# Second mixer of a three-block network: six of the eight tiles at its head in the seven-product form, the token sums made earlier

## The chip, the cores and the metric

One core of a Trainium2 chip runs the whole program: TensorE (PE) for matmuls, VectorE (DVE), ScalarE (ACT) and GpSimd (POOL) for the rest, and SyncE (SP), whose queue issues the loads. The metric is the device time of one execution in microseconds (us); the kernel before has a median of 3561.53 us over three runs.

## The reference, cut to what matters

Three blocks follow each other on 512 tokens of width 1024, all in float32. The change lies in the second, whose mixer begins with one wide projection of the normalized tokens; a part of its columns, `xbc`, goes through a causal convolution of four taps and a silu, and is then cut into the values `xs` and the matrices B and C of a state-space scan.

```python
xn = rmsnorm_2(h, mix_norm_w[l])
proj = xn @ w_in[l]
g_a, g_b, za, z, xbc, dt_raw = jnp.split(proj, splits, axis=-1)
...
xbc = jax.nn.silu(causal_dwconv(xbc, conv_w, conv_b))
xs, Bm, Cm = jnp.split(xbc, [SSM_INNER, SSM_INNER + SSM_GROUPS * SSM_STATE], axis=-1)
...
dt = jax.nn.softplus(dt_raw.astype(jnp.float32) + dt_bias.astype(jnp.float32))
A = -jnp.exp(a_log.astype(jnp.float32))
y = ssd_scan(xs, dt, A, Bm, Cm) + d_skip[:, None] * xs
```

B and C are 512 columns each: eight tiles of 128 channels by 512 tokens. `xs` is sixteen tiles.

## The kernel before

All engines run one program written out by hand; semaphores order them, and each engine does its own instructions strictly in the order in which the code lists them. Weights come through a ring of four slots of 1 MB (256 columns by 1024 rows); `Product` is the plan of one weight matrix, `send` loads a slot when the one that used its place is done, and `WeightStream.run` sends the rest of a plan and the first slots of the next.

**Two forms of a product.** In the plain form (`tile_pe`, matmul at L2495) a tile of 128 channels takes eight matmuls of 512 tokens, one for each 128 rows of weights. In the seven-product form (class `Sevens`, matmul at L1092) the two tiles of one slot are made together: channels, rows and tokens are each cut in halves, and seven products of half size, each of four matmuls of 256 tokens, take the place of eight. The order of the products is 1, 2, 6, 5, 7, 3, 4. For this, POOL adds up weights for each slot (`sums_pool`, L1000 to L1006, four sums), and once for a mixer it adds up the halves of the tokens (`Halves.first_sums` L913 to L917, `last_sum` L922, which overwrites a part of the tokens). Product 6 waits for the first token sums and the weight sums, product 7 for the last token sum. DVE and ACT put the products together as they end: `one_act` copies the first, `three_into_dve`, `five_into_dve` and `all_into_dve` add up the rest.

**The head of the second mixer** (class `SecondMixer`). The row for dt, 32 channels, comes first (L2554, in `tensor`), on tokens not yet scaled; DVE then scales the eight token tiles (L341). PE goes on with the eight tiles of plan `bc` in the plain form, in three PSUM banks in turn. DVE meanwhile makes the decay times from dt in `times_dve`: L3143 to L3149, ACT's exponential and logarithm, L3151 to L3156 (a scan), and four L3159, all on 32 partitions. They end with the signal `ended`, for which PE waits in `times_pe` (L2618) behind the fourth of the eight tiles; `acum_ready`, just before, is what SyncE waits for to write the decay line to memory and read it back spread out. DVE convolves each tile from its bank (`convolve_dve`, L3177 and L3180), ACT makes the silu (`silu_act`, L2883). Behind the fourth tile DVE also takes the turned times out of PSUM (`by_token_dve`), and ACT makes two exponentials of them (`token_exps_act`).

**What follows.** The side work (`side_pe`) is the sixteen tiles of `xs` and the sixteen of the gated part in the seven-product form, in jobs of 28 matmuls. It is cut up and laid between other matmuls of PE by `side_until`, which goes on until so many matmuls are issued. First come four groups (`group_pe`, L2638): each waits for its C tile's silu, for ACT's copy of the group before (L2812) and DVE's mask of the group before (L3004). Then the sixteen pairs of heads (`turn_pe` L2651, `states_pe`, `outputs_pe`). The xs jobs are already convolved in the form that the change uses: the products are added up in the PSUM banks 4 and 5, ACT begins the tile with the last tap and the bias (`begin_act`, L2891), DVE adds the three other taps (`taps_dve`, L3127, six steps for two tiles), ACT makes the silu.

**POOL's order** is: wait for the scaled tiles and for `by_token`, the first token sums, `relative_pool(0)` (L2778), the weight sums of the first side slot, wait for the last `bc` tile, the last token sum, more weight sums.

Of the kernel before, what the change touches and what calls it, by code (L numbers as in the profile page):

```python
# [20 lines left out]
P = 128  # L21
# [2318 lines left out]
class SecondMixer:  # L2340

    ORDER = (("bc", 8),)
    ROOTS = (3, 5, 9, 11)
    DENSE = ("ssm_z", "gate_a2", "w_proj_a", "gate_b2", "w_proj_b", "w_out2")

    def __init__(self, K, d, tables, X, U, plans, sums, norm):
# [7 lines left out]
        banks, parts = (7, 2, 0, 1), [self.u_sums + 6 * T + i * HALF_BANK for i in range(4)]  # L2356
        self.side = Sevens(K, [plans[name] for name in ("xs", "gmlp_u", "gmlp_v")], banks, self.side_sums_at, parts, by_token=[plans["gmlp_v"]])
        self.dense = Sevens(K, [plans[name] for name in self.DENSE], banks, self.weight_sums_at, parts, self.made, self.side)
# [39 lines left out]
    def take_signals(self):  # L2398
        K = self.K
        self.s = {name: K.sems.take(n) for name, n in dict(  # L2400
            loaded=16 * 5, w_loaded=16, spatial_loaded=16 * 3, cleared=1,
            rates=1, folded=1, logs=1, acum_ready=1, ended=1, turned_times=1, by_token=1, token_exps=1, end_ready=1, line_stored=16,
            ab0=16 * 8, ab1=16 * 8, first=4, read0=3, read1=3, read2=2, begun=16, convolved=16, ready=24, grouped=4, copied=4, masked=4,
            turned=16, carried=16, states=16, stated=16, rel=16, aged_raw=16, decays=16, aged=16, weighted=16, out=16, summed=16,
            turned_w=1, w_ready=1, measured=1, rooted_v=1, offsets=1, centred=8, normed=8, mixed=8, biased=8, gated=8,
            z_open=8, opened=16, squares=16, added=12, gsummed=4, groot=4, scaled=16, a_open=8, b_open=8, merged=4, made=8,
            u_open=4, v_open=4, u_summed=2, a_summed=1, b_summed=4, out_summed=4).items()}
# [100 lines left out]
    def side_pe(self, pe):  # L2508
        for j in range(len(self.side.jobs)):
            for _ in self.side.job_pe(pe, j, self.u_side, self.first_side_pe if j == 0 else lambda pe, m, p: None):  # L2510
                yield 1
        for _ in self.job_pe(pe, "ssm_z", 0):
            yield 1

    def first_side_pe(self, pe, m, p):
        if m in (2, 5, 3) and p == 0:
            pe.wait_ge(*self.was_read({2: 5, 5: 6, 3: 7}[m]))
        if m in (6, 7) and p == 0:
            pe.wait_ge(*self.s["u_summed"](1 if m == 6 else 2))
# [25 lines left out]
    def tensor(self, pe):  # L2545
# [4 lines left out]
        for kt in range(KD):  # L2550
# [157 lines left out]
    def gpsimd(self, pool):  # L2708
# [83 lines left out]
    def scalar(self, act):  # L2792
# [21 lines left out]
        self.begin_act(act, 0)  # L2814
        self.xs_silu_act(act, 0)
        ends = self.job_ends(("one", "begin", "silu", "open"))
        for slot in range(3 * SSM_PAIRS):
# [3 lines left out]
            for at, kind, job in ends:  # L2821
                if at == slot and kind == "one":
                    G.one_act(act, job)
                elif at == slot and kind == "begin":
                    self.begin_act(act, job)
                elif at == slot and kind == "silu":
                    self.xs_silu_act(act, job)
                elif at == slot and kind == "open":
                    self.gelu_act(act, job - 8)
# [54 lines left out]

    def begin_act(self, act, j):

        S = self.s
        act.wait_ge(*self.side.read_all(j + 1))
        for i in range(2):
            t = 2 * j + i  # L2890
            act.activation(self.A(self.xs + t * T, T), self.raw(i), ACT.Identity, scale=self.V("ssm_conv_w_2")(3 * 24 + t),  # L2891
                           bias=self.V("ssm_conv_b_2")(t)).then_inc(S["begun"].h, 1)

    def xs_silu_act(self, act, j):
        for t in (2 * j, 2 * j + 1):
            x = self.A(self.xs + t * T, T)
            act.wait_ge(*self.s["convolved"](t + 1))
            act.activation(x, x, ACT.Silu).then_inc(self.s["ready"].h, 1)
# [88 lines left out]
    def vector(self, dve):  # L2987
# [3 lines left out]
        self.times_dve(dve, own)  # L2991
        for c in range(8):
            if c == 4:
                self.by_token_dve(dve, own)
            if c == 6:
                n = NT * SSM_HEADS
                dve.wait_ge(*S["token_exps"](1))
                dve.tensor_tensor(A(self.end_n, n), A(self.end_n, n), A(self.dt_n, n), ALU.mult).then_inc(S["end_ready"].h, 1)
            self.convolve_dve(dve, own, c)
        for g in range(SSM_GROUPS):  # L3000
# [97 lines left out]
    def side_dve(self, dve, own, kind, j):  # L3098
        G, B = self.side, self.K.bank
        if kind == "taps":  # L3100
            self.taps_dve(dve, own, j)
        elif j < 8:
# [4 lines left out]
            else:  # L3107
                G.all_into_dve(dve, j, by(self.K.ps[:, 4 * T + HALF_BANK:5 * T + HALF_BANK], HALF_BANK))
        else:
# [10 lines left out]

    def taps_dve(self, dve, own, j):
        for i in range(2):
            t = 2 * j + i
            x, raw = self.A(self.xs + t * T, T), self.raw(i)
            dve.wait_ge(*self.s["begun"](t + 1))
            for n in range(1, 4):
                step = dve.scalar_tensor_tensor(out=x[:, n:T], in0=raw[:, 0:T - n], scalar=self.V("ssm_conv_w_2")((3 - n) * 24 + t), in1=x[:, n:T],  # L3127
                                                op0=ALU.mult, op1=ALU.add)
# [1539 lines left out]
def plan_weights(K, d):  # L4668
# [240 lines left out]
```

## Time and profile before

| what | value |
|---|---|
| runs | 3559.13, 3561.53, 3562.15 us |
| span of the profiled execution | 3560.2 us |
| instructions | 46864 |
| PE busy | 3529.1 us (99%) |
| DVE busy | 1623.2 us (46%) |
| POOL busy | 1572.1 us (44%) |
| ACT busy | 769.7 us (22%) |
| head of the second mixer (first plain tile to the end of the first side job) | 1578 to 1652 us of the span |

The page gives for the profiled execution its span, from the first to the last instruction, and no other time. A timeline line is: start, duration, engine, line of the code, operation, output<-inputs, count, and in brackets the idle time of the engine before it and what ended that. The chip runs a float32 matmul as two records, so a plain tile is 16 records and a job 56. A record's end is modelled, and starts of matmuls that follow each other are the better measure of their time.

### The profile page before, as it was taken

Reading aid. Unit: us, or ns where it says so; the run is one execution under the profiler, and the core shown is the slowest. Engines: PE = TensorE matmul, PEld = TensorE weight load, DVE = VectorE, ACT = ScalarE, POOL = GpSimd, SP = SyncE. Lnnn points to the kernel's source line nnn. Section 1 sums busy time; section 2 is a strip of 40 time slices with the busy share of each in tenths; the row PEclk is TensorE's granted clock in tenths of the full one; section 3 lists DMA queues with packets and bytes.
Section 4 is the critical chain, followed back from the end, with each engine's and each line's share of the span. In section 5 each row is a group of like instructions: output and inputs, shape, how many; then the busy total and the mean of one; then the engine's idle time right before and its main releaser. Section 6 shows DMA issues by size and latency. Waiting matters only on the chain.

```text
span 3560.2 us, 46864 instructions
## 1 busy us (share of the span) xinstructions
PE 3529.1 (99%) x19401; PEld 2900.3 (81%) x19401; DVE 1623.2 (46%) x2576; ACT 769.7 (22%) x1397; POOL 1572.1 (44%) x1310
## 2 busy tenths in 40 slices
PE   8999999999999999999999999999999999999999
PEld 7888888678888888867888888888887558668888
DVE  3221222533336322136746633688622475358851
ACT  2000142332111100013434300100012455320000
POOL 4454312005445354527885664366640122036653
PEclk9999999999999999999999999999999999999999
DMA  4322333423332332232323222233223410033322
GB/s 138 83 83 86 85 67 72 78 60 54 83 72 85 90 86 83 86 102 83 107 95 101 83 84 94 83 83 93 79 89 104 83 36 6 6 83 88 90 82 73
DMA packets 370391, 286.37 MB, mean 80 GB/s; under 512 B 11283, under 2 KB 360083, under 8 KB 370180
## 3 DMA queue, kind: packets, MB, share of 16 engines
q1 hardware_dynamic: 367876, 279.44, 29.1%
q10 hardware_dynamic: 2304, 3.95, 0.3%
q8 instruction: 154, 2.52, 0.3%
q14 instruction: 57, 0.47, 0.0%
HBM read 280.64 MB, written 2.72 MB: 80 GB/s over the span
## 4 chain that ended last, share of the span: by engine, by line
PE 97%; DVE 1%; ACT 1%; issue 1%; POOL 0%; DMA 0%; SPq 0%; DVEq 0%; POOLq 0%; ACTq 0%
PE psum L618 44%; PE psum L1092 24%; PE psum L1058 3%; PE psum L3581 2%; PE psum L1780 2%; PE psum L1495 2%; PE psum L2495 2%; PE psum L4435 2%; PE psum L4166 1%; PE psum L587 1%; PE psum L3676 1%; PE psum L1766 1%; PE psum L3538 1%; PE psum L1745 1%; PE psum L1638 1%
## 5 line engine op out<-in xcount | busy, mean ns | idle before, releaser
L537 POOL TENSOR_TENSOR work<-weight_ring 128x512 f32<-128x512 f32 x132 | 163.5, 1238 | 894.0 <-PE psum L618 731.0
L618 PE MATMUL psum<-work 128*128 128x256 f32 (+1 forms) x2400 | 551.4, 381 | 0.0
L618 PEld LDWEIGHTS psum<-work 128*128 128x128 f32 x2400 | 456.0, 190 | 66.0
L618 PE MATMUL psum<-work,weight_ring 128*128 128x256 f32 (+1 forms) x2080 | 481.8, 381 | 0.0
L618 PE MATMUL psum<-normalized,weight_ring 128*128 128x256 f32 (+1 forms) x2016 | 468.4, 382 | 2.6 <-DVE normalized L738 2.6
L618 PEld LDWEIGHTS psum<-work,weight_ring 128*128 128x128 f32 x2080 | 395.2, 190 | 57.2
L618 PEld LDWEIGHTS psum<-normalized,weight_ring 128*128 128x128 f32 x2016 | 384.0, 191 | 60.9 <-DVE normalized L738 3.8
L762 DVE TENSOR_TENSOR work<-work,psum 128x512 f32<-128x512 f32 (+1 forms) x100 | 68.7, 687 | 641.8 <-PE psum L618 641.8
L1092 PE MATMUL psum<-work 128*128 128x256 f32 x1376 | 320.8, 379 | 0.0
L1092 PE MATMUL psum<-work,weight_ring 128*128 128x256 f32 x1280 | 299.7, 379 | 0.0
L1092 PEld LDWEIGHTS psum<-work 128*128 128x128 f32 x1376 | 260.5, 190 | 37.9 <-issue 3.4
L696 ACT ACTIVATE work<-psum 128x256 f32<-128x256 f32 (+1 forms) x100 | 38.6, 386 | 1093.8 <-PE psum L618 1093.8
L1092 PEld LDWEIGHTS psum<-work,weight_ring 128*128 128x128 f32 x1280 | 242.5, 190 | 34.3 <-issue 1.7
L1000 POOL TENSOR_TENSOR work<-weight_ring 128x512 f32<-128x512 f32 x72 | 93.3, 1295 | 381.7 <-PE psum L1092 339.0
L1092 PE MATMUL psum<-normalized,weight_ring 128*128 128x256 f32 x1024 | 239.2, 380 | 0.0
L799 DVE SCALAR_TENSOR_TENSOR work<-work,vector_columns 128x510 f32<-128x510 f32 (+1 forms) x176 | 223.8, 1330 | 0.0
L1092 PEld LDWEIGHTS psum<-normalized,weight_ring 128*128 128x128 f32 x1024 | 192.6, 190 | 27.7 <-issue 2.5
L542 POOL TENSOR_TENSOR work<-weight_ring,work 128x512 f32<-128x512 f32 x132 | 186.6, 1414 | 0.0
L540 POOL TENSOR_TENSOR weight_ring<-weight_ring 128x512 f32<-128x512 f32 x132 | 175.3, 1328 | 0.0
L539 POOL TENSOR_TENSOR work<-work,weight_ring 128x512 f32<-128x512 f32 x132 | 168.1, 1273 | 10.4
L618 PE MATMUL psum<-normalized,work 128*128 128x256 f32 (+1 forms) x672 | 159.9, 381 | 0.0
L618 PEld LDWEIGHTS psum<-normalized,work 128*128 128x128 f32 x672 | 127.7, 190 | 18.5
(561 smaller groups left out, 5165.9 us busy)
## 6 DMA issues: line engine op xcount, KB each, us to landing
weight_ring<-in_w_in SPq DMA_DIRECT2D x73, 1024.0 KB, 7.3
weight_ring<-in_w_ffn_in SPq DMA_DIRECT2D x88, 512.0 KB, 5.1
weight_ring<-in_ffn_w_up SPq DMA_DIRECT2D x44, 512.0 KB, 4.7
weight_ring<-in_ffn_up SPq DMA_DIRECT2D x44, 512.0 KB, 5.1
weight_ring<-in_w_ffn_out SPq DMA_DIRECT2D x16, 1024.0 KB, 5.1
weight_ring<-in_w_out SPq DMA_DIRECT2D x12, 1024.0 KB, 5.1
work<-decay_sums SPq DMA_DIRECT2D x16, 512.0 KB, 4.3
weight_ring<-in_w_proj_b SPq DMA_DIRECT2D x8, 1024.0 KB, 5.1
```

The source lines that it names most:

```text
L537: own(pool.tensor_tensor(s1, a21, a22, ALU.add))
L539: own(pool.tensor_tensor(s2, s1, a11, ALU.subtract))
L540: pool.tensor_tensor(a21, a11, a21, ALU.subtract)
L542: pool.tensor_tensor(s4, a12, s2, ALU.subtract).then_inc(self.weight_sums.h, 1)
L618: last = pe.matmul(K.ps[:, self.BANK[m] * T:self.BANK[m] * T + self.H], left(m, p), right(pe, m, p), start=first and p == 0, stop=last_par ...
L799: last = dve.scalar_tensor_tensor(out=acc[ct][:, n:T], in0=raw[ct][:, 0:T - n], scalar=weight[ct][n], in1=acc[ct][:, n:T], op0=ALU.mult, o ...
L1000: own(pool.tensor_tensor(s1, a21, a22, ALU.add))
L1058: last = pe.matmul(self.half_bank(m), source.right(m, p)[:, t * P:(t + 1) * P], self.token_left(plan, k, n, m, p), start=p == 0 and m in ( ...
L1092: last = pe.matmul(self.half_bank(m), self.left(plan, k, n, m, p), source.right(m, part * pairs + p), start=first and p == 0 and m in (1, ...
L1495: last = pe.matmul(K.bank(b + h, HALF), plan.slot(k)[:, kt, ct * P:(ct + 1) * P], U[:, at:at + HALF], start=kt == 0, stop=kt == KD - 1)
L1780: last = pe.matmul(K.bank(self.side_bank(place), 256, rows, (t % 2) * 256), U[:, kt * TM + t * P:kt * TM + t * P + rows], plan.slot(k)[:, ...
L2495: last = pe.matmul(self.bank_of(place), plan.slot(k)[:, kt, ct * P:(ct + 1) * P], src[:, kt * stride:kt * stride + T], start=kt == 0, stop ...
```

## The change

Plan `bc` is cut in two: `bc_first`, one slot (two tiles), stays in the plain form; the other three slots, still named `bc`, become three jobs of a new `Sevens` object, `early`. These six tiles are convolved as the xs jobs are: from PSUM banks 4 and 5, with `begin_act`, `taps_dve` and a silu. The transposes of the times, which stood behind the fourth plain tile, now stand behind the second, ahead of the three jobs; so do `by_token_dve` and `token_exps_act` in their engines' orders. POOL makes the first token sums as soon as the tiles are scaled, then the weight sums of the first early slot, the last token sum when the two plain tiles are done, and the weight sums of the second and third slot; only then does it wait for `by_token`. The weight sums of the early jobs lie where the first xs tiles will be. The groups are laid behind 8, 13, 18 and 23 matmuls of the first side job in place of 5, 10, 15 and 20.

```diff
-    ORDER = (("bc", 8),)
+    ORDER = (("bc_first", 2),)
+    EARLY = 3
...
+        early_sums_at = [[self.xs + (3 * n + i) * T for i in range(3)] for n in range(self.EARLY)]
+        self.early = Sevens(K, [plans["bc"]], banks, early_sums_at, parts)
+        self.side = Sevens(K, [plans[name] for name in ("xs", "gmlp_u", "gmlp_v")], banks, self.side_sums_at, parts, after=self.early,
+                           by_token=[plans["gmlp_v"]])
...
         self.weights(sp, "dt")
+        self.weights(sp, "bc_first")
         sp.wait_ge(*S["acum_ready"](1))
...
+    def early_side_pe(self, pe, m, p):
+        if m in (5, 3) and p == 0:
+            pe.wait_ge(*self.was_read({5: 0, 3: 1}[m]))
         if m in (6, 7) and p == 0:
             pe.wait_ge(*self.s["u_summed"](1 if m == 6 else 2))
...
-        for c in self.whole_tiles_pe(pe, "bc"):
-            if c == 3:
-                self.times_pe(pe)
+        for _ in self.whole_tiles_pe(pe, "bc_first"):
+            pass
+        self.times_pe(pe)
+        for j in range(self.EARLY):
+            for _ in self.early.job_pe(pe, j, self.u_side, self.early_side_pe if j == 0 else lambda pe, m, p: None):
+                pass
...
-            self.side_until(side, 5 * (g + 1))
+            self.side_until(side, 8 + 5 * g)
...
         pool.wait_ge(*self.norm.scaled(KD))
+        self.u_side.first_sums(pool, own, 0, KD // 2).then_inc(S["u_summed"].h, 1)
+        G, E = self.side, self.early
+        E.sums_pool(pool, 0)
+        pool.wait_ge(*self.plans["bc_first"].done(0))
+        self.u_side.last_sum(pool, 0, KD // 2).then_inc(S["u_summed"].h, 1)
+        E.sums_pool(pool, 1)
+        E.sums_pool(pool, 2)
         pool.wait_ge(*S["by_token"](1))
-        self.u_side.first_sums(pool, own, 0, KD // 2).then_inc(S["u_summed"].h, 1)
-        G = self.side
         self.relative_pool(pool, 0)
         G.sums_pool(pool, 0)
-        pool.wait_ge(*self.plans["bc"].done(3))
-        self.u_side.last_sum(pool, 0, KD // 2).then_inc(S["u_summed"].h, 1)
...
-        for c in range(8):
-            if c == 4:
-                self.token_exps_act(act)
+        for c in range(2):
             self.silu_act(act, c)
-        G = self.side
+        self.token_exps_act(act)
+        G, E = self.side, self.early
+        for j in range(self.EARLY):
+            E.one_act(act, j)
+            if j:
+                self.channel_silu_act(act, j - 1)
+            self.begin_act(act, j)
         G.one_act(act, 0)
+        self.channel_silu_act(act, self.EARLY - 1)
...
-        for c in range(8):
-            if c == 4:
-                self.by_token_dve(dve, own)
-            if c == 6:
+        for c in range(2):
+            self.convolve_dve(dve, own, c)
+        self.by_token_dve(dve, own)
+        for j in range(self.EARLY):
+            self.early.three_into_dve(dve, j, K.bank(4, HALF_BANK))
+            self.early.five_into_dve(dve, j, K.bank(5, HALF_BANK, P, HALF_BANK))
+            self.early.all_into_dve(dve, j, self.raw_others())
+            self.taps_dve(dve, own, j)
+            if j == 0:
...
-    add("bc", w, KD, 4, block(6144 + 2 * D))
+    add("bc_first", w, KD, 1, block(6144 + 2 * D))
+    add("bc", w, KD, 3, block(6144 + 2 * D + 256))
```

## Rows read from the trace of the kernel before

**Rows 1.** The page, engine shares: busy us (share of the span) xinstructions
```profile
PE 3529.1 (99%) x19401; PEld 2900.3 (81%) x19401; DVE 1623.2 (46%) x2576; ACT 769.7 (22%) x1397; POOL 1572.1 (44%) x1310
```
**Rows 2.** Windows view: stretch, length, PE, PEld, DVE, ACT, POOL busy (xcount), PEclk, DMA
```profile
1578.00:1652.00 74.00, 74.00 (x248) 41.51 (x248) 38.99 (x63) 16.82 (x24) 24.95 (x20) 1.00 0.37 115
```
**Rows 3.** Timeline of PE, 1578 to 1664 us
```profile
1578.17 27.73 PE L2495 MATMUL psum<-normalized,weight_ring 128*128 128x512 f32 x64
1605.83 0.24 PE L2618 MATMUL psum<-identity,work 32*128 32x32 f32 x1
...
1637.07 0.38 PE L2638 MATMUL psum<-work 128*128 128x128 f32 x2
...
1638.39 1.46 PE L1092 MATMUL psum<-normalized,weight_ring 128*128 128x256 f32 x6
...
1650.59 1.89 PE L1092 MATMUL psum<-work,weight_ring 128*128 128x256 f32 x8
1652.32 3.62 PE L1092 MATMUL psum<-normalized,weight_ring 128*128 128x256 f32 x16
...
1658.36 0.60 PE L2651 MATMUL psum<-identity,work 128*128 128x128 f32 x4
```
**Rows 4.** Timeline of POOL, 1610 to 1638 us
```profile
1610.04 2.35 POOL L913 TENSOR_TENSOR work<-normalized 128x1024 f32<-128x1024 f32 x1 [40.69 <-DVE work L3170]
...
1622.76 1.27 POOL L1000 TENSOR_TENSOR work<-weight_ring 128x512 f32<-128x512 f32 x1
...
1635.15 2.38 POOL L922 TENSOR_TENSOR normalized<-normalized 128x1024 f32<-128x1024 f32 x1 [7.28 <-PE psum L2495]
```
**Rows 5.** Timeline of DVE, 1575 to 1589 us
```profile
1575.67 4.91 DVE L341 TENSOR_TENSOR normalized<-normalized,work 128x512 f32<-128x512 f32 x8 [6.48 <-PE psum L2554]
...
1581.20 0.47 DVE L3145 TENSOR_SCALAR work<-work 32x512 f32<-32x512 f32 x1
1581.71 0.41 DVE L3147 TENSOR_SCALAR work<-work 32x512 f32<-32x512 f32 x1
1582.16 0.68 DVE L3149 SCALAR_TENSOR_TENSOR work<-work 32x512 f32<-32x512 f32 x1
1585.48 0.68 DVE L3151 TENSOR_TENSOR work<-work 32x512 f32<-32x512 f32 x1 [2.64 <-ACT work L2803]
1586.19 0.47 DVE L3154 TENSOR_SCALAR work<-work 32x512 f32<-32x512 f32 x1
1586.70 1.21 DVE L3156 TENSOR_TENSOR_SCAN work<-work 32x512 f32<-32x512 f32 x1
1587.95 0.86 DVE L3159 TENSOR_SCALAR work<-ones,work 32x128 f32<-32x128 f32 x4
```
**Rows 6.** Timelines of DVE and POOL in the next feed-forward part
```profile
2300.89 1.00 DVE L794 TENSOR_SCALAR work<-work,vector_columns 128x512 f32<-128x512 f32 x2
...
2319.42 2.25 DVE L794 TENSOR_SCALAR work<-work,vector_columns 128x512 f32<-128x512 f32 x2
2320.06 1.33 POOL L539 TENSOR_TENSOR work<-work,weight_ring 128x512 f32<-128x512 f32 x1
2321.35 1.45 POOL L540 TENSOR_TENSOR weight_ring<-weight_ring 128x512 f32<-128x512 f32 x1
```
**Rows 7.** Timeline of DVE, the taps of side job 0
```profile
1654.16 4.54 DVE L3127 SCALAR_TENSOR_TENSOR work<-psum,vector_columns,work 128x511 f32<-128x511 f32 x6 [0.85 <-ACT work L2891]
```
**Rows 8.** Windows view, columns as in rows 2: third mixer, and the kernel's start
```profile
2881.50:2887.50 6.00, 2.66 (x8) 1.35 (x8) 2.75 (x7) 1.80 (x5) 6.00 (x9) 1.00 0.54 178
2887.60:2894.30 6.70, 6.54 (x22) 5.01 (x23) 3.95 (x15) 3.20 (x9) 1.01 (x1) 0.50 0.00 0
30.60:34.00 3.40, 3.40 (x9) 2.65 (x8) 3.22 (x5) 2.32 (x3) 0.00 (x0) 0.50 0.05 12
```
**Rows 9.** Timeline of ACT, 1638 to 1640 us
```profile
1638.31 0.63 ACT L2883 ACTIVATE work<-work 128x512 f32<-128x512 f32 x1 [6.23 <-DVE work L3180]
...
1639.11 0.59 ACT L2812 ACTIVATE work<-psum 128x512 f32<-128x512 f32 x1
```

More of the change, by code:

```diff
@@ L2402, in take_signals @@
             rates=1, folded=1, logs=1, acum_ready=1, ended=1, turned_times=1, by_token=1, token_exps=1, end_ready=1, line_stored=16,
-            ab0=16 * 8, ab1=16 * 8, first=4, read0=3, read1=3, read2=2, begun=16, convolved=16, ready=24, grouped=4, copied=4, masked=4,
+            ab0=16 * 8, ab1=16 * 8, first=1, read0=1, read1=1, begun=22, convolved=22, ready=24, grouped=4, copied=4, masked=4,
             turned=16, carried=16, states=16, stated=16, rel=16, aged_raw=16, decays=16, aged=16, weighted=16, out=16, summed=16,
@@ L2509, in side_pe @@
         for j in range(len(self.side.jobs)):
-            for _ in self.side.job_pe(pe, j, self.u_side, self.first_side_pe if j == 0 else lambda pe, m, p: None):
+            for _ in self.side.job_pe(pe, j, self.u_side, lambda pe, m, p: None):
                 yield 1
@@ L2513, in side_pe @@
             yield 1
-    def first_side_pe(self, pe, m, p):
-        if m in (2, 5, 3) and p == 0:
-            pe.wait_ge(*self.was_read({2: 5, 5: 6, 3: 7}[m]))
+    def early_side_pe(self, pe, m, p):
+        if m in (5, 3) and p == 0:
+            pe.wait_ge(*self.was_read({5: 0, 3: 1}[m]))
         if m in (6, 7) and p == 0:
@@ L2813, in scalar @@
         self.decays_act(act, 0)
-        self.begin_act(act, 0)
-        self.xs_silu_act(act, 0)
+        self.begin_act(act, self.EARLY)
+        self.channel_silu_act(act, self.EARLY)
         ends = self.job_ends(("one", "begin", "silu", "open"))
@@ L2824, in scalar @@
                 elif at == slot and kind == "begin":
-                    self.begin_act(act, job)
+                    self.begin_act(act, self.EARLY + job)
                 elif at == slot and kind == "silu":
-                    self.xs_silu_act(act, job)
+                    self.channel_silu_act(act, self.EARLY + job)
                 elif at == slot and kind == "open":
@@ L2883, in silu_act, with convolved_tile, begin_act, channel_silu_act @@
         act.activation(at, at, ACT.Silu).then_inc(self.s["ready"].h, 1)
-    def begin_act(self, act, j):
-        S = self.s
-        act.wait_ge(*self.side.read_all(j + 1))
-        for i in range(2):
[L2890 to L2897, printed above, removed]
+    def convolved_tile(self, job, i):
+        early = 2 * self.EARLY
+        n = 2 * job + i
+        return (16 + 2 + n, self.A(self.bt + (2 + n) * T, T)) if n < early else (n - early, self.A(self.xs + (n - early) * T, T))
+    def begin_act(self, act, job):
+        E = self.EARLY
+        act.wait_ge(*(self.early.read_all(job + 1) if job < E else self.side.read_all(job - E + 1)))
+        for i in range(2):
+            channel, x = self.convolved_tile(job, i)
+            act.activation(x, self.raw(i), ACT.Identity, scale=self.V("ssm_conv_w_2")(3 * 24 + channel),
+                           bias=self.V("ssm_conv_b_2")(channel)).then_inc(self.s["begun"].h, 1)
+    def channel_silu_act(self, act, job):
+        for i in range(2):
+            _, x = self.convolved_tile(job, i)
+            act.wait_ge(*self.s["convolved"](2 * job + i + 1))
             act.activation(x, x, ACT.Silu).then_inc(self.s["ready"].h, 1)
@@ L2998, in vector @@
                 dve.tensor_tensor(A(self.end_n, n), A(self.end_n, n), A(self.dt_n, n), ALU.mult).then_inc(S["end_ready"].h, 1)
-            self.convolve_dve(dve, own, c)
         for g in range(SSM_GROUPS):
@@ L3100, in side_dve @@
         if kind == "taps":
-            self.taps_dve(dve, own, j)
+            self.taps_dve(dve, own, self.EARLY + j)
         elif j < 8:
@@ L3107, in side_dve @@
             else:
-                G.all_into_dve(dve, j, by(self.K.ps[:, 4 * T + HALF_BANK:5 * T + HALF_BANK], HALF_BANK))
+                G.all_into_dve(dve, j, self.raw_others())
         else:
@@ L3119, in raw, with raw_others, taps_dve @@
         return self.K.bank(4 + i)
-    def taps_dve(self, dve, own, j):
+    def raw_others(self):
+        return by(self.K.ps[:, 4 * T + HALF_BANK:5 * T + HALF_BANK], HALF_BANK)
+    def taps_dve(self, dve, own, job):
         for i in range(2):
-            t = 2 * j + i
-            x, raw = self.A(self.xs + t * T, T), self.raw(i)
-            dve.wait_ge(*self.s["begun"](t + 1))
+            channel, x = self.convolved_tile(job, i)
+            raw = self.raw(i)
+            dve.wait_ge(*self.s["begun"](2 * job + i + 1))
             for n in range(1, 4):
-                step = dve.scalar_tensor_tensor(out=x[:, n:T], in0=raw[:, 0:T - n], scalar=self.V("ssm_conv_w_2")((3 - n) * 24 + t), in1=x[:, n:T],
+                step = dve.scalar_tensor_tensor(out=x[:, n:T], in0=raw[:, 0:T - n], scalar=self.V("ssm_conv_w_2")((3 - n) * 24 + channel), in1=x[:, n:T],
                                                 op0=ALU.mult, op1=ALU.add)
```

1 line of the change is left out of this document (removed).

## The prediction, made before the change was run

> **What bounds the kernel now.** I read the engine shares of the page first: TensorE (PE) is busy 99% of the span and VectorE (DVE) and GpSimd (POOL) under half each [rows 1]. Then the stretch that the change touches, 1578 to 1652 us: PE is busy in 74.00 of its 74.00 us, at the full granted clock [rows 2]. So the head of the second mixer is bound by the number of matmul columns, nothing waits there on another engine, and the reader should see two things: every column taken away is time won, and any wait that is put in front of PE is time lost, since there is no idle time to take it from. The question is which of the two is larger, so I read in the timelines how long before PE needs them the results of DVE, ACT and POOL are there.
>
> **The matmuls taken away.** Four tiles in the plain form are 64 matmul records in 27.73 us, the next thing starting 27.66 us after the first [rows 3], so 6.87 us a tile with the pipeline's end taken off. A seven-product job makes two tiles with seven products of four matmuls, 56 records; eight records take 1652.32 - 1650.59 = 1.73 us [rows 3], so a job is 7 x 1.73 = 12.11 us. Three jobs instead of six tiles: 6 x 6.87 = 41.2 less 36.3, a gain of 4.9 us. All of it lies on PE, so all of it counts. Against the whole time that is 0.14%; the measurement can tell about 0.2%, 7.1 us, from no change, so even the whole gain would not show.
>
> **The weights.** SyncE still sends the small slot of dt, then four slots of 1 MB in the same order against the same ring; only the plan names differ. It then waits for acum_ready, as before. Price nothing.
>
> **The token sums, moved ahead.** POOL's three first sums (2.35 us each [rows 4]) now start when the eighth scaled tile is written, at 1575.67 + 4.91 = 1580.6 [rows 5], not at 1610.0. Behind them come four weight sums (1.27 each [rows 4]), the last token sum (2.38 [rows 4]) and four more weight sums. For PE they are early enough: the first job reaches product 6 (which needs the first of them) after two products, 3.5 us after the end of the times' transposes. But from 1580.5 to 1588.8 DVE runs a chain that turns dt into decay sums: L3145, L3147, L3149, ACT's exponential and logarithm (2.64 us of idle DVE), L3151, L3154, the scan L3156 and four L3159 [rows 5]. Today POOL is idle all that time.
>
> That costs something. In the feed-forward part two L794 (scalar operation, SBUF to SBUF) take 1.00 us where POOL is idle and 2.25 where POOL adds weights; POOL's own L540 takes 1.45 there [rows 6], the like step L1000 alone 1.27 [rows 4]. The two engines take turns, one whole instruction each: L794 and POOL's next sum start interleaved, and each ends the later by what is left of the other. DVE operations that read PSUM and one SBUF tile keep their length beside POOL: the six convolution steps of a side job take 4.54 us [rows 7] while POOL adds weights, 0.75 each.
>
> The Trainium skill ("SBUF — State Buffer", section "Who interferes with whom") says the same and speaks against this change: a vector operation with two SBUF inputs, or in the mode that uses both ports, and a GpSimd operation that reads SBUF hold a shared pair of ports for their whole instruction, and the later one blocks. Rows 6 agree. By it the scan, which reads two SBUF tiles, waits too, which no row shows; by the rows alone, with a scan that goes on beside POOL, the wait below would be 5 to 8 us in place of 8 to 9.
>
> So I walk the chain with turns, as an estimate from these rows; a DVE step starts about 0.2 us before the record of the POOL step ahead of it ends. L3145 arrives at 1581.2, in the first sum (1580.7 to 1583.1): done 1583.3. L3147 waits for the second sum (to 1585.5): done 1585.7. L3149 waits for the third (to 1587.9): done 1588.4. ACT's part, 2.6: 1591.0. L3151 meets a weight sum (to 1592.2): done 1592.6. L3154 waits for the next (to 1593.8): done 1594.0. The scan waits for the last token sum (to 1596.2): 1597.2. The four L3159 share their time with two or three weight sums of the second slot: done at 1599.9 to 1601.0, not 1588.8.
>
> **Who waits for that.** The transposes of the times were behind four tiles, at 1605.83 [rows 3]; now they are behind two. PE is there at 1578.17 + 2 x 6.87 = 1591.9. Today's end of the chain would leave 3.1 us of slack; the stretched one makes PE wait 8.0 to 9.1 us, I take 8.6. Queued behind the wait on PE are all three new jobs and the side jobs, so nothing covers it. SyncE's wait for acum_ready gets longer too; the load of the first xs slot goes out some 9 us later, but its sums are due only near 1622.
>
> No row shows a DVE operation on 32 partitions, or the scan, beside POOL. Bounds: 0 us of wait if these don't take turns, 10.6 if each L3159 waits for a weight sum of its own. L794 is nearest (same operation and row length, other partitions), so I take the turns in full.
>
> **The clock after the wait.** The granted clock was half (1.2 GHz) from 2887.6 to 2894.3, after 6 us in which PE was busy 2.66 us, and from 30.6 to 34.0 near the kernel's start [rows 8]. An idle stretch of 8 us should make it fall as well, and work goes on at half speed for 3.4 to 6.7 us: a loss of 1.7 to 3.4, I take 2.3. If the wait is much shorter, this price is gone too.
>
> **The convolution from PSUM.** In side job 0 the taps start 1.84 us after the job and take 4.54 [rows 3, 7], so they end 6.4 us after it. After the third new job PE does two products (3.46), group 0 (1.32, from 1637.07 to 1638.39 [rows 3]) and 1.25 products more, and is at group 1 after 6.9 us. Group 1 waits for group 0's ACT copy, which is queued behind the last silu (0.63, then 0.59 [rows 9]), at 7.6 to 7.7: a wait of 0.75 us. The bounds are 0 and 1.5. The groups after it find their inputs: each comes 3.5 us after the one before, and mask and copy take under 0.8. The side job's own silu then ends some 0.4 us before turn_pe, which is at 6.04 us after it (1658.36 [rows 3]): price nothing, 0.5 if that cover is short. Between the new jobs DVE has 12.1 us for about 9 us of work, so their banks are free in time.
>
> **The sum.** Against the profiled execution, 3560.2 us: -4.9 + 8.6 + 2.3 + 0.75 = +6.7. The median of the runs shown is 3561.53, 1.3 above that span, so the forecast is 3561.5 + 6.7 = 3568.2 us: a little slower, at the edge of what can be measured.
>
> **The rivals.**
> 1. No turns on these operations: the chain ends at 1588.8 as now, 3.1 us before PE asks, and the clock stays. -4.9 + 0.75: 3557.4 us, faster by 0.12%. For it: no row has these shapes beside POOL. Against it: L794 and the other two-input steps all stretch. It decides for itself if the chain ends by 1591.9, that is if it grows by less than 3.1 us. Chance 0.12.
> 2. Some of it: only the operations before ACT, or all but the scan, take turns. The wait is then 3 to 6 us and the clock may fall only briefly: -4.9 + 0.75 + 4.5 + 1.7 = +2, 3563.6 us. Chance 0.15.
> 3. The wait is at its upper bound and the low clock lasts its longer time: -4.9 + 0.75 + 10.6 + 3.4 = +9.9, 3571.4 us. Chance 0.18.
> The forecast itself (3566 to 3570) has 0.55.
>
> **How the numbers follow.** The range takes in cases 2, 3 and the forecast, with 1 us for the runs: 3560 to 3573; rival 1 and the far ends are left out. Slower by over 0.2% needs 3568.7: all of rival 3 and somewhat under half of the forecast's case, 0.42. Faster by over 0.2% is beyond the whole gain: 0.02. The rest, 0.56, is within 0.2%.
>
> **What would show it.** Right: in the new trace POOL's first sums start near 1580.7; L3145 to L3159 each last 0.5 to 2.5 us longer than now; the first transpose of the times starts near 1600 with 8 us of idle PE ahead of it, put down to DVE; the granted clock is half for some microseconds after it; six tiles' worth of columns take 36.3 us; group 1 has an idle time below 1 us ahead of it. Wrong: L3159 ends before 1592 and PE goes on without a gap (rival 1), or new gaps open inside the three jobs, which would mean that DVE or a bank was late where I gave it 3 us.

## The result, and the profile after

| | median, us | lowest to highest | runs |
|---|---|---|---|
| before | 3560.87 | 3558.17 to 3563.38 | 13 |
| after | 3568.06 | 3565.10 to 3573.18 | 13 |

Medians and ranges, here and below, leave out disturbed executions, and a kernel whose profile fell on one is judged by its times alone. The changed kernel takes 1.0022 [1.0015, 1.0029] of the time before: 7.2 us more, where 6.7 was forecast (3568.2 us). It is slower, at the edge of what can be told from no change.

The page of after, its span and the shares of the engines:

```profile
span 3571.3 us, 47052 instructions
...
PE 3529.6 (99%) x19473; PEld 2918.1 (82%) x19473; DVE 1636.3 (46%) x2585; ACT 774.0 (22%) x1406; POOL 1588.4 (44%) x1322
```

This says almost nothing: PE's busy time is that of [rows 1] within 0.5 us, since the matmul time that was saved is made up for by other matmuls, which run at half clock. What changed is seen in the head of the second mixer alone. The timeline of PE in after, from the first plain tile to the end of the first side job:

```profile
1579.44 14.00 PE L2500 MATMUL psum<-normalized,weight_ring 128*128 128x512 f32 x32
1602.54 0.31 PE L2626 MATMUL psum<-identity,work 32*128 32x32 f32 x1 [9.10 <-DVE work L3189]
...
1605.24 6.04 PE L1092 MATMUL psum<-normalized,weight_ring 128*128 128x256 f32 x16
1611.11 3.62 PE L1092 MATMUL psum<-work 128*128 128x256 f32 x16
...
1619.75 3.62 PE L1092 MATMUL psum<-normalized,weight_ring 128*128 128x256 f32 x16
...
1631.83 3.62 PE L1092 MATMUL psum<-normalized,weight_ring 128*128 128x256 f32 x16
...
1651.53 0.46 PE L2646 MATMUL psum<-work 128*128 128x128 f32 x2 [0.50 <-ACT work L2828]
...
1662.07 3.62 PE L1092 MATMUL psum<-normalized,weight_ring 128*128 128x256 f32 x16
```

Behind the two plain tiles PE stands idle for 9.10 us, for the last step of DVE's decay chain (L3189, the former L3159). Then the transposes of the times take 2.70 us (1602.54 to 1605.24) and the first 16 records of the jobs take 5.87 (1605.24 to 1611.11), where 16 records at the full clock take 3.46 [rows 3]: the engine is at half its clock. The starts of the second and the third job (1619.75, 1631.83) are 12.08 us apart. Group 1 waits 0.50 us for ACT. From 1579.44 to 1662.07 the head takes 82.63 us, against 1652.32 - 1578.17 = 74.15 before [rows 3]: 8.48 more.

The windows of after, columns as in [rows 2]: the first part of the wait, the whole wait, the transposes with the first records, the rest of the head, and then the kernel's start and a place in the third mixer:

```profile
1593.44:1596.30 2.86, 0.00 (x1) 0.00 (x0) 2.79 (x3) 0.28 (x1) 2.86 (x3) 1.00 0.00 0
1593.44:1602.54 9.10, 0.00 (x1) 0.00 (x1) 8.99 (x8) 0.28 (x1) 9.02 (x7) 0.66 0.14 43
1602.54:1609.96 7.42, 7.42 (x27) 6.46 (x28) 6.67 (x12) 1.91 (x3) 1.09 (x1) 0.50 0.97 307
1609.96:1662.00 52.04, 51.54 (x262) 45.71 (x262) 25.66 (x44) 15.20 (x25) 20.46 (x20) 1.00 0.20 62
29.60:36.40 6.80, 6.28 (x15) 4.87 (x15) 6.62 (x8) 2.32 (x3) 0.00 (x0) 0.50 0.09 22
3077.70:3081.10 3.40, 3.40 (x55) 2.04 (x46) 0.73 (x4) 0.00 (x0) 0.00 (x0) 0.50 0.05 19
```

In the whole wait DVE is busy 8.99 and POOL 9.02 of 9.10 us: two engines at work side by side, and PE with nothing. The granted clock is still full in the first 2.86 us of it, falls to 0.50 within it, and stays there for 7.42 us of PE's work. In the last 52 us only the 0.50 before group 1 is lost.

The span of the profiled execution grew by 11.1 us (3571.3 against 3560.2). The head has 8.48 of it. The head also starts 1.27 us later (1579.44 against 1578.17), since the kernel's start was at half clock for 6.8 us here and for 3.4 in before [rows 8], and some 1.35 us come after it, where the window at 3077.7 is at half clock in this execution. The change touches neither place. A run's time is its span and 1.9 us (this one took 3573.18, the highest of its 13), so that part is this execution's, not the kernel's.

The timeline of DVE in after, from the end of the scaling to the end of the chain:

```profile
1582.47 2.08 DVE L3175 TENSOR_SCALAR work<-work 32x512 f32<-32x512 f32 x1
1584.58 2.47 DVE L3177 TENSOR_SCALAR work<-work 32x512 f32<-32x512 f32 x1
1587.08 2.73 DVE L3179 SCALAR_TENSOR_TENSOR work<-work 32x512 f32<-32x512 f32 x1
1592.45 1.60 DVE L3181 TENSOR_TENSOR work<-work 32x512 f32<-32x512 f32 x1 [2.64 <-ACT work L2814]
1594.09 1.37 DVE L3184 TENSOR_SCALAR work<-work 32x512 f32<-32x512 f32 x1
1595.49 3.24 DVE L3186 TENSOR_TENSOR_SCAN work<-work 32x512 f32<-32x512 f32 x1
1598.77 3.72 DVE L3189 TENSOR_SCALAR work<-ones,work 32x128 f32<-32x128 f32 x4
```

And that of POOL for the same time:

```profile
1581.93 2.35 POOL L913 TENSOR_TENSOR work<-normalized 128x1024 f32<-128x1024 f32 x1 [11.30 <-DVE normalized L341]
1584.35 2.42 POOL L915 TENSOR_TENSOR work<-normalized,work 128x1024 f32<-128x1024 f32 x1
1586.85 2.43 POOL L917 TENSOR_TENSOR work<-normalized,work 128x1024 f32<-128x1024 f32 x1
1589.23 1.72 POOL L1000 TENSOR_TENSOR work<-weight_ring 128x512 f32<-128x512 f32 x1
...
1595.14 2.51 POOL L922 TENSOR_TENSOR normalized<-normalized 128x1024 f32<-128x1024 f32 x1
1597.62 2.17 POOL L1000 TENSOR_TENSOR work<-weight_ring 128x512 f32<-128x512 f32 x1
```

Each of the DVE steps listed here, but one of the four L3189, ends shortly behind the end of a POOL step. L3175 ends at 1584.55, 0.27 us behind the first sum (to 1584.28), L3177 at 1587.05, 0.28 behind the second (to 1586.77), L3179 at 1589.81, 0.53 behind the third (to 1589.28), the scan at 1598.73, 1.08 behind the last token sum (to 1597.65). Alone the same steps took 0.47, 0.41, 0.68 and 1.21 us [rows 5], so more than half of each one's own time lies behind POOL's step: it waits for that step to end and then runs. POOL pays too: its weight sums beside them take 1.72 and 2.17 in place of 1.27 [rows 4]. Of the four L3189, which are one line above, the view by source line has the shortest, the median and the longest in ns:

```profile
L3189 DVE TENSOR_SCALAR work<-ones,work x4: 269/1188/1291, 1598.8 to 1601.2; 32x128 f32<-32x128 f32 x4
```

One by one they take 1.10, 0.27, 1.27 and 1.29 us. The first ends behind POOL's L1000 (to 1599.79), the second follows it at once, and the third and the fourth end behind the next two POOL steps (to 1601.19 and 1602.41): four operations, three turns.

### The profile page after: what moved, and what is told of

Its sections match the earlier page's. It is cut to its first block, busy times and chain, and to the rows that moved or that the text cites. A ratio compares the mean times of both kernels' runs of the same rounds, so it can differ in the third digit from the quotient of the medians.

```text
span 3571.3 us, 47052 instructions
## 1 busy us (share of the span) xinstructions
PE 3529.6 (99%) x19473; PEld 2918.1 (82%) x19473; DVE 1636.3 (46%) x2585; ACT 774.0 (22%) x1406; POOL 1588.4 (44%) x1322
## 3 DMA queue, kind: packets, MB, share of 16 engines
q10 hardware_dynamic: 2304, 3.95, 0.3%
## 4 chain that ended last, share of the span: by engine, by line
PE 96%; DVE 2%; ACT 1%; issue 1%; POOL 0%; DMA 0%; SPq 0%; DVEq 0%; POOLq 0%; ACTq 0%
PE psum L618 44%; PE psum L1092 25%; PE psum L1058 3%; PE psum L3611 2%; PE psum L1780 2%; PE psum L1495 2%; PE psum L4465 2%; PE psum L4196 1%; PE psum L587 1%; PE psum L3706 1%; PE psum L1766 1%; PE psum L3568 1%; PE psum L1745 1%; PE psum L1638 1%; PE psum L1604 1%
## 5 line engine op out<-in xcount | busy, mean ns | idle before, releaser
L618 PEld LDWEIGHTS psum<-work 128*128 128x128 f32 x2400 | 456.0, 190 | 66.0
L618 PEld LDWEIGHTS psum<-normalized,weight_ring 128*128 128x128 f32 x2016 | 384.2, 191 | 61.4 <-DVE normalized L738 4.3
L1092 PE MATMUL psum<-work 128*128 128x256 f32 x1424 | 331.5, 379 | 0.0
L1092 PEld LDWEIGHTS psum<-work 128*128 128x128 f32 x1424 | 269.6, 190 | 39.2 <-issue 3.3
L1000 POOL TENSOR_TENSOR work<-weight_ring 128x512 f32<-128x512 f32 x75 | 98.4, 1312 | 408.7 <-PE psum L1092 367.4
L1092 PE MATMUL psum<-normalized,weight_ring 128*128 128x256 f32 x1096 | 258.1, 382 | 0.0
L1092 PEld LDWEIGHTS psum<-normalized,weight_ring 128*128 128x128 f32 x1096 | 207.9, 192 | 29.8 <-issue 2.1
```

What stands on the lines that cost most here:

```text
L618: last = pe.matmul(K.ps[:, self.BANK[m] * T:self.BANK[m] * T + self.H], left(m, p), right(pe, m, p), start=first and p == 0, stop=last_par ...
L1000: own(pool.tensor_tensor(s1, a21, a22, ALU.add))
L1092: last = pe.matmul(self.half_bank(m), self.left(plan, k, n, m, p), source.right(m, part * pairs + p), start=first and p == 0 and m in (1, ...
```

## The experiments

**The theory** is that of the forecast: DVE's decay chain and POOL's early sums take turns, the chain so ends 12 us later, PE waits for it with all three jobs behind the wait, and the clock falls meanwhile. **The rivals:** the chain is late for another reason (its move to a place ahead of the tiles, the new order of ACT or SyncE), the three jobs themselves lose time, or the clock's fall costs nothing. Diffs are against the changed kernel, but for the second, which is against the kernel before.

### The chain without turns

The chain's intermediate values are put in two PSUM banks, that of the dt product and one that is free then, so that its steps no longer read two tiles of SBUF or go from SBUF to SBUF. POOL's order stays as changed.

```diff
+        raw = K.bank(5, rows=SSM_HEADS)
-        own(act.activation(dt, dt, ACT.Exp))
+        own(act.activation(raw, dt, ACT.Exp))
...
-        z, m, dt, acum = (A(at, T, H) for at in (self.tz, self.tm, self.dt, self.acum))
+        z, m, dt, acum = K.bank(4, rows=SSM_HEADS), *(A(at, T, H) for at in (self.tm, self.dt, self.acum))
...
-        own(dve.tensor_tensor(dt, dt, m, ALU.add))
+        own(dve.tensor_tensor(dt, raw, m, ALU.add))
...
-            last = dve.tensor_scalar(A(self.ends + c * P, P, H), K.ones[H, :], A(self.acum + (c + 1) * P - 1, 1, H), None, ALU.mult)
+            last = dve.tensor_scalar(A(self.ends + c * P, P, H), z[:, 0:P], 0.0, A(self.acum + (c + 1) * P - 1, 1, H), ALU.mult, ALU.add)
```

> The changed kernel with one thing different: the chain from dt to the decay sums keeps its middle results in PSUM (banks 4 and 5, free at that time), so that none of its DVE steps reads two SBUF tiles or runs from SBUF to SBUF. POOL's sums stay where the change put them. Theory of turns: beside POOL the steps now keep their lengths (0.4 to 0.9 us, the scan 1.2), the chain ends near 1589 us, 3 us before PE asks, the 9.1 us of idle PE and the half clock after it are gone, and the gain of the six tiles is left: 3560.9 - 4.9 + 0.5 = 3556.5 us. Rival, that the place of the transposes behind two tiles is too early whatever POOL does: the idle time stays near 9 us, 3568 us. Rival, that DVE is slowed by something else of POOL's (all its work, not pairs of SBUF operands): steps still 1 to 2 us longer, 3562 to 3568 us.

Measured: 3556.49 us (3554.46 to 3557.88, 11 runs), 0.9988 [0.9979, 0.9997] of before, which took 3561.08 on that chip. The timeline of DVE with this edit:

```profile
1580.68 0.75 DVE L3177 TENSOR_SCALAR psum<-psum,work 32x512 f32<-32x512 f32 x1
...
1582.18 0.67 DVE L3181 SCALAR_TENSOR_TENSOR work<-work,psum 32x512 f32<-32x512 f32 x1
...
1586.87 1.21 DVE L3188 TENSOR_TENSOR_SCAN work<-work,psum 32x512 f32<-32x512 f32 x1
1588.11 1.11 DVE L3191 TENSOR_SCALAR work<-psum,work 32x128 f32<-32x128 f32 x4
```

The timeline of POOL with it:

```profile
1580.13 2.35 POOL L913 TENSOR_TENSOR work<-normalized 128x1024 f32<-128x1024 f32 x1 [11.31 <-DVE normalized L341]
...
1587.31 1.27 POOL L1000 TENSOR_TENSOR work<-weight_ring 128x512 f32<-128x512 f32 x1
```

The sums lie where they lay beside the chain, and no step of either engine is stretched; the chain ends at 1589.2, some 2.4 us before PE asks. The window of PE over the tiles, the transposes and the three jobs, columns as in [rows 2]:

```profile
1578.00:1636.00 58.00, 58.00 (x253) 45.16 (x252) 36.38 (x62) 16.81 (x26) 39.75 (x32) 1.00 0.45 144
```

PE is busy 58.00 of 58.00 us at the full clock, as before [rows 2]. One edit of how the two engines share SBUF takes the whole loss away: 11.6 us less than the changed kernel, 4.59 less than before. The forecast's gain of 4.9 for the matmuls and the 0.50 that group 1 waits here too make -4.4. So the new order of the engines and the jobs lose nothing by themselves.

The Trainium skill ("SBUF — State Buffer", section "Who interferes with whom") says that a vector instruction with at most one input in SBUF, outside the modes with two ports, doesn't contend with GpSimd, and that one with two inputs in SBUF contends with a GpSimd instruction that reads SBUF. The rows agree with both: with an operand in PSUM a step takes 0.67 to 1.21 us beside the sums, and the scan, which took 3.24 in after with two inputs in SBUF, takes 1.21 with one.

### The early sums alone

The kernel before, with its eight plain tiles, and only POOL's first three token sums moved ahead of the wait for `by_token`.

```diff
         pool.wait_ge(*self.norm.scaled(KD))
+        self.u_side.first_sums(pool, own, 0, KD // 2).then_inc(S["u_summed"].h, 1)
         pool.wait_ge(*S["by_token"](1))
-        self.u_side.first_sums(pool, own, 0, KD // 2).then_inc(S["u_summed"].h, 1)
```

> The kernel before with one part of the change alone: POOL's three first token sums start when the tiles are scaled, the rest waits for the turned times as before. Theory of turns: L3145, L3147 and L3149 stretch to about 2.1, 2.5 and 2.7 us as in the changed kernel, the chain ends some 6 us later (near 1595 us), but the transposes are asked for only at 1605.8, so PE has no idle time and the time is that of before, 3561 us, within 2 us. Rival, that the early sums cost by themselves (PE or the loads slowed by POOL's reads): 3563 us or more with PE's columns longer.

Measured: 3561.25 us (3558.39 to 3562.36, 10 runs), 1.0001 [0.9992, 1.0010] of before. The timeline of DVE:

```profile
1580.96 2.08 DVE L3145 TENSOR_SCALAR work<-work 32x512 f32<-32x512 f32 x1
1583.08 2.47 DVE L3147 TENSOR_SCALAR work<-work 32x512 f32<-32x512 f32 x1
1585.59 2.74 DVE L3149 SCALAR_TENSOR_TENSOR work<-work 32x512 f32<-32x512 f32 x1
...
1593.43 0.86 DVE L3159 TENSOR_SCALAR work<-ones,work 32x128 f32<-32x128 f32 x4
```

The first three steps are as long as in after, to 0.01 us, in a kernel in which nothing but the sums has moved: the sums stretch the chain, not its new place. The steps behind ACT meet no POOL work and are as before. The chain ends at 1594.3, 5.5 us later than before [rows 5], and the time doesn't move, since PE asks for it only at 1605.6, behind four plain tiles. The stretch costs nothing until a consumer stands close behind the chain.

### Two more tiles in the plain form

Four plain tiles and two early jobs; the transposes stand behind four tiles again, as before. The waits and counts that follow from this are left out of the lines shown; one matters below: POOL's last token sum waits for all four plain tiles.

```diff
-    ORDER = (("bc_first", 2),)
-    EARLY = 3
+    ORDER = (("bc_first", 4),)
+    EARLY = 2
```

> The changed kernel with four tiles in the plain form and two jobs in place of two and three, so that the transposes of the times stand behind four tiles again; POOL's sums stay early. Theory: the chain is stretched just as in the changed kernel and ends near 1601 us, but PE asks only at 1605.7, so there is no idle time and no half clock: 3560.9 - 2 x 1.6 + 0.5 = 3558.2 us. Rival, that the seven-product form at the head costs by itself (convolution from PSUM, banks, DVE late): new gaps in or behind the two jobs and 3561 us or more.

Measured: 3558.47 us (3556.89 to 3559.39, 11 runs), 0.9993 [0.9984, 1.0002]. The time came out as expected, two lines of the working didn't. The timeline of DVE:

```profile
1593.44 1.21 DVE L3185 TENSOR_TENSOR_SCAN work<-work 32x512 f32<-32x512 f32 x1
1594.69 0.86 DVE L3188 TENSOR_SCALAR work<-ones,work 32x128 f32<-32x128 f32 x4
```

That of POOL:

```profile
1605.90 2.38 POOL L922 TENSOR_TENSOR normalized<-normalized 128x1024 f32<-128x1024 f32 x1 [12.77 <-PE psum L2500]
```

That of PE, the fourth tile:

```profile
1598.68 7.13 PE L2500 MATMUL psum<-normalized,weight_ring 128*128 128x512 f32 x16 [0.43 <-DVE work L3209]
```

The chain ended at 1595.5 and not near 1601. POOL's last token sum waits for the last plain tile, now the fourth, so POOL was idle for 12.77 us and the scan and L3188 ran alone. And the fourth tile waited 0.43 us for a bank: DVE, held up by the chain, had not yet convolved the tile that was in it. That wait is a small form of after's: any work that stands behind the chain on DVE is late by its growth.

### The clock's share

38 matmuls into an unused bank are put ahead of PE's wait for the chain; their result isn't used.

```diff
+        for _ in range(38):
+            pe.matmul(K.bank(6, P), K.ones[:, :], K.ones[:, :], start=True, stop=True)
         self.times_pe(pe)
```

> The changed kernel with 38 idle matmuls (128 by 128 columns of ones, result unused, some 8.3 us at full clock) issued on PE ahead of the transposes of the times, which fill the wait but take none of it away. Theory of two costs (the wait itself, and a half clock after it): the transposes start at the same time as in the changed kernel, the granted clock stays full behind them, and the time falls by the clock's share, 1.7 to 3.6 us: 3568.1 - 2.5 = 3565.6 us. Rival, that the low clock costs nothing (PE would have waited for DVE or ACT there anyway): 3568 us, within 1.

Measured: 3567.4 us (3564.87 to 3569.84, 10 runs), 1.0018 [1.0009, 1.0028]. The timeline of PE:

```profile
1593.19 8.65 PE L2565 MATMUL psum<-ones 128*128 128x128 f32 x76
1602.55 0.24 PE L2628 MATMUL psum<-identity,work 32*128 32x32 f32 x1 [0.71 <-DVE work L3191]
...
1604.05 3.72 PE L1092 MATMUL psum<-normalized,weight_ring 128*128 128x256 f32 x16
...
1648.02 0.46 PE L2648 MATMUL psum<-work 128*128 128x128 f32 x2 [0.50 <-ACT work L2830]
```

The window over the transposes and the first records, columns as in [rows 2], which answers to the third of after's:

```profile
1602.55:1609.97 7.42, 7.42 (x43) 6.70 (x44) 6.66 (x12) 1.92 (x3) 1.09 (x1) 1.00 0.97 308
```

The transposes start where they do in after (1602.55 against 1602.54), but at the full clock, and take 1.50 us in place of 2.70. Counted from the first tile, group 1 comes after 1648.02 - 1579.35 = 68.67 us, in after 1651.53 - 1579.44 = 72.09: 3.4 less. Yet the medians of the two kernels, 3567.4 and 3568.06, don't separate. The trace showed the clock's cost, and the times did not, so it was measured once more, beside the changed kernel on one chip, with 41 matmuls:

> The changed kernel, unaltered, beside the next three on one chip, so that they can be compared with it and not only with the kernel before. 3568 us; idle PE of 9.1 us ahead of the transposes, and a stretch of half clock behind it whose length may differ from execution to execution (7.4 us of work in the profile seen so far; the median of the runs, 7.2 us over before, leaves room for about 2.5 us lost, 5 us of work).

Measured for the changed kernel, unaltered: 3568.09 us (3565.92 to 3570.02, 10 runs), 1.0022 [1.0013, 1.0031] of before, 3561.08 on this chip. The wait in the timeline of PE, then its windows, columns as in [rows 2], the first and the last part of the wait and what follows:

```profile
1600.32 0.31 PE L2626 MATMUL psum<-identity,work 32*128 32x32 f32 x1 [9.09 <-DVE work L3189]
```

```profile
1591.20:1595.47 4.27, 0.02 (x1) 0.00 (x0) 4.20 (x3) 0.28 (x1) 4.27 (x4) 1.00 0.00 0
1595.50:1600.30 4.80, 0.00 (x0) 0.00 (x0) 4.76 (x6) 0.00 (x0) 4.72 (x4) 0.50 0.28 79
1600.32:1609.10 8.78, 8.78 (x30) 7.50 (x31) 6.67 (x12) 3.26 (x6) 1.09 (x1) 0.50 0.84 265
```

The wait is 9.09 us here, and the half clock covers 8.78 us of the work behind it, against 7.42 in the first profile. The low stretch itself is as long in both, 13.6 us (1596.3 to 1609.96 there, 1595.5 to 1609.1 here). It began 2.9 us after PE's last tile there and 4.3 us here, so 6.2 and 4.8 us of it fell in the wait, where PE had nothing to lose.

> As the kernel with 38 idle matmuls ahead of the transposes, with 41 of them, so that the 0.7 us still idle there closes. Theory of two costs: the clock stays full in every execution, so the time is 4.7 us over before, 3565.6, and 2 to 3 us under the changed kernel run beside it. Rival: within 1 us of the changed kernel; then the low clock costs little in most executions, and what the wait itself costs must be larger than its 9.1 us of idle time shows.

Measured: 3563.8 us (3562.85 to 3565.49, 10 runs), 1.0010 [1.0001, 1.0019]. That is 4.3 us less than the changed kernel beside it, and no run of the one falls among the runs of the other. Its profile isn't read. On this chip filling the wait gives back 4.3 us; on the other, 0.7 by the medians (with a kernel measured in another set of runs) and 3.4 by the trace. That 4.3 need not all be the clock behind this wait: the kernel stands 2.7 us above before, where -4.9, a wait of 9.1 and the 0.5 of group 1 make 4.7, so 2 us are not accounted for. The half clock also comes at places that no edit here touches, and not for the same time in every execution (for one of them, see the last experiment). The cost is real; its size in the median of many runs isn't settled better than that.

### The sums behind the chain

POOL waits for the end of the decay chain and only then makes its sums.

```diff
         pool.wait_ge(*self.norm.scaled(KD))
+        pool.wait_ge(*S["ended"](1))
         self.u_side.first_sums(pool, own, 0, KD // 2).then_inc(S["u_summed"].h, 1)
```

> The changed kernel with POOL's sums held back until the chain on DVE has ended, so that the two never meet. Theory of turns: chain steps as in the kernel before, chain ends near 1589 us, transposes without a gap at 1592. The sums then come late instead: first sums to 1596, first weight sums to 1601.2, while PE asks for them at product 6 of the first job near 1597, so PE waits 4.3 us there. 3560.9 - 4.9 + 0.5 + 4.3 = 3560.8 us, and up to 2 us more if the clock falls in that wait. Rival, that the chain is slow by its place in the changed program: the gap ahead of the transposes stays, 3568 us or more.

Measured: 3562.43 us (3559.41 to 3565.39, 10 runs), 1.0005 [0.9996, 1.0015]. The timeline of POOL:

```profile
1589.34 2.36 POOL L913 TENSOR_TENSOR work<-normalized 128x1024 f32<-128x1024 f32 x1 [19.60 <-DVE work L3190]
```

That of PE:

```profile
1592.49 0.24 PE L2626 MATMUL psum<-identity,work 32*128 32x32 f32 x1
...
1601.66 5.38 PE L1092 MATMUL psum<-work 128*128 128x256 f32 x16 [3.95 <-POOL work L1006]
```

The window behind the gap, columns as in [rows 2]:

```profile
1601.70:1605.00 3.30, 3.30 (x8) 2.67 (x9) 0.00 (x0) 0.00 (x0) 3.30 (x2) 0.50 0.03 5
```

The chain runs as before and PE passes the transposes without a gap. The wait moves one step on, to product 6 of the first job, which needs POOL's sums: 3.95 us, and the 16 records behind it take 5.22 us to the next start (1606.88) in place of 3.46, so 1.8 for the clock. -4.9 + 3.95 + 1.8 + 0.5 = +1.35, and 3562.43 - 3561.08 = +1.35 was measured. That they agree so closely is chance: the head of this profile is 1.67 us longer than before's, and the medians don't resolve tenths. Neither of these two orders of POOL's sums will do by itself: early, they hold up the chain; late, the jobs.

### The chain in PSUM, and the groups one step later

The first edit, and besides it ACT copies group 0 ahead of the last silu, with the groups laid one matmul later.

```diff
-            self.side_until(side, 8 + 5 * g)
+            self.side_until(side, 9 + 5 * g)
...
-        self.channel_silu_act(act, self.EARLY - 1)
+        self.channel_silu_act(act, self.EARLY - 1, (0,))
         for g in range(SSM_GROUPS):
+            if g == 1:
+                self.channel_silu_act(act, self.EARLY - 1, (1,))
```

> The kernel with the chain in PSUM, and two small things for the 0.5 us wait ahead of group 1: ACT copies group 0 before the last silu of the head, and each group stands one matmul later (behind 9, 14, 19, 24). Expected: the 0.5 us gap ahead of group 1 closes, nothing opens at the first turn of heads, 0.3 to 0.5 us less than the kernel with the chain in PSUM, 3556 us: 4.5 to 5 us under before.

Measured: 3555.0 us (3554.36 to 3556.11, 10 runs), 0.9987 [0.9978, 0.9996]. The window over the whole head, and one in the third mixer, columns as in [rows 2]:

```profile
1579.00:1655.00 76.00, 76.00 (x355) 61.30 (x354) 45.40 (x78) 26.20 (x37) 46.55 (x37) 1.00 0.35 110
2883.00:2890.00 7.00, 5.58 (x31) 3.64 (x31) 6.26 (x24) 4.30 (x14) 1.25 (x2) 1.00 0.00 0
```

Not one gap is left, and this is the fastest of the kernels here: 6.1 us less than before on its chip, where -4.9 is accounted for. In the profile the head, to the start of the second side job, takes 69.21 us against 74.15 [rows 3], which is 4.94 less. The rest lies outside it. The second window is the place where the granted clock of the kernel before was half for 6.7 us [rows 8]. Here it stays full, and PE needs 6.52 us (2883.41 to 2889.93) for what took 8.63 before (2887.76 to 2896.39). That is a gain of 2.1 us at a place that the edit doesn't touch. The profile of the sums behind the chain shows no fall there either, and those of the changed kernel do. How often it comes in the other executions isn't known.

## Why the prediction was right

The sign, the place and the mechanism were as forecast, and the sum, +6.7, stands beside +7.2. Point by point:

- **The matmuls taken away, -4.9.** Confirmed: a job takes 12.08 us (12.11 forecast), and with the long wait gone the kernel is 4.59 us faster than before.
- **The chain with turns.** The head of this execution starts 1.27 us late; with that taken off, L3175 to L3184 end at 1583.3, 1585.8, 1588.5, 1592.8 and 1594.2, within 0.2 us of the walk (1583.3, 1585.7, 1588.4, 1592.6, 1594.0), the scan at 1597.5 (1597.2 forecast). No row had shown a step on 32 partitions, or the scan, beside POOL; they took turns in full, as the forecast took from the nearest row, L794 [rows 6].
- **The four L3189** took 3.72 us, near the upper end of the forecast: they shared their time with three weight sums, where two or three were forecast. Had each waited for a weight sum of its own, the wait would have been at the forecast's bound of 10.6 us. With the 1.27 us taken off they end at 1601.2, and PE's wait was 9.10 us, where 8.6 was taken from 8.0 to 9.1.
- **The clock, 2.3, was too small for the two profiles.** The forecast let the half clock last 3.4 to 6.7 us, by the two stretches of [rows 8]. It lasted 7.42 and 8.78 us of work in the two profiles of after. The transposes lose 1.2 us in both, the first 16 records 2.4 and 3.1, so the term is 3.6 and 4.3, above its upper bound of 3.4. The low stretch lasted 13.6 us both times, longer than either of [rows 8], and the loss is set by how much of it falls on work. One of the two stretches of [rows 8] came behind 6 us in which PE was still busy for 2.66, and at the kernel's start the length varies, 3.4 us there and 6.8 in after; two stretches were too few for a bound.
- **Group 1, 0.75.** It waited 0.50 for ACT's copy, as forecast; no other group did, nor `turn_pe`, nor the jobs.
- **The sum.** In the profile the head's terms are -4.9 + 9.1 + 3.6 + 0.5 = +8.3, and 8.48 is read. By the medians it is 7.2. In the second profile of the changed kernel the head is 9.16 us longer than before's. Why the medians lie 1.3 us or more below the profiled heads is open; the interval of the ratio, 5 to 10 us, holds both. The record points to the clock: both profiles are of the longest execution of their sets (3573.18 of 13, 3570.02 of 10), and of the 13 the two with the lowest mean granted clock (0.996) are the two longest, while the four with the highest (0.998) take 3565.10 to 3567.80. The mean is over the whole span, so it doesn't say at which place the clock was lower. If the waits of the medians are those of the profiles, 7.2 + 4.9 - 9.1 - 0.5 = 2.5 us are left for the clock, close to the 2.3 forecast; if the profiles are typical, the sum came as near as 0.5 us in part by luck. The runs don't decide which.

Of the rivals, no turns at all (3557.4) is what the chain in PSUM made of this kernel: 3556.5. It was the right price for a mechanism that didn't hold here.

## What to carry to other kernels

Work that is moved into the idle time of one engine can be paid for by another: before moving GpSimd's sums ahead, look for what VectorE does at that time from SBUF to SBUF, and who stands behind it. A stretched chain is free as long as its reader has slack; the change took the slack (two tiles of PE) and the cover in one step. If two such streams must overlap, put an operand of the short one in PSUM: a step was up to 0.3 us longer that way than alone in SBUF, and the kernel got back 11.6.

## What the runs showed of the hardware

- **A scan and operations on 32 partitions take turns with GpSimd as full ones do.** The scan went from 1.21 to 3.24 us, a scalar operation of 32x512 from 0.47 to 2.08: the length is POOL's step, not the operation's own.
- **Short operations behind each other are little cover for each other.** Four scalar operations of 32x128 took 0.86 us together alone and 3.72 beside POOL, 1.10, 0.27, 1.27 and 1.29 one by one: two ran behind the same POOL step, the others behind one each.
- **With an operand in PSUM a step runs through beside GpSimd.** A scalar operation took 0.75 us beside the sums, where from SBUF to SBUF it took 2.08 there and 0.47 alone. How long it takes with PSUM and no sums beside it was not measured.
- **What a low clock costs depends on how much of the low stretch falls on work.** Around the same 9.1-us wait it was half for 13.6 us in both profiles, but for 7.42 and 8.78 us of unbroken work (cost 3.6 and 4.3 us), since it fell at another point of the wait. At the kernel's start it was half for 3.4 us in one execution and 6.8 in another; the 3.95-us wait of the late sums cost 1.8.
